# Order of the opening's projection chunks, and the times at which its loads are requested

### What is the reference?

```python
h = rms_norm(x, ln_mix_pre)
proj = einsum('bsd,de->bse', h, w_in)          # the opening works on this
c_q, c_kv, k_r, sb_qkv, q_m, gate_logits = split(proj)
c_q = rms_norm(c_q, q_norm)                    # 384 columns: chunks 0, 1, 2
c_kv = rms_norm(c_kv, kv_norm)                 # 256 columns: chunks 3, 4
# k_r (rotary key): chunk 5; stick-breaking q and k: chunks 6 to 13; memory queries q_m: 14 to 17
q, k, v = from c_q, c_kv and rope(positions)   # latent attention, 8 heads
o_mla = causal_softmax_attention(q, k, v)
o_sb = stick_breaking_attention(sq, sk, sv)
o_mem = memory_cross_attention(q_m, rms_norm(mem) @ w_mem_kv)
x = x + rms_norm(sum(sigmoid(gates_i) * (o_i @ w_branch_out_i)) @ w_out)
h = rms_norm(x); x = x + rms_norm(relu(h @ w_up)**2 @ w_down)
```

### Which lines change?

The opening projects chunks 0, 1, 2, 3, 4, 6 and 7 of block 0, then turns two quarters of block 1, projects chunk 8, and turns the other two. Before, it projected 0, 1, 2, turned one quarter, projected 6, turned one, projected 7 and turned two. The sum of squares for the queries is taken behind chunk (0, 3) and its root comes on ScalarE ahead of the statistics of block 1; the sum for keys and values is taken behind (0, 7). The weights are requested in the new order, four chunks more ahead of the value weights w1v. On SyncE the positions wait for the rows of block 1, the memory rows and the store of block 0's rows for chunk (1, 8), the store of block 1's rows and the second positions for chunk (1, 12). The angle steps stand behind the chunks of block 1 where they stood behind those of block 0.

```diff
--- before.py
+++ after.py
@@ -325,8 +325,8 @@
     LATE = [0, 1, 2, 12, 13, 3, 4, 14, 15, 16, 17, 5]
 
     SECOND = [0, 1, 2, 5, 3, 4]
-    OPENING = [(0, 3), (0, 4)] + [(n, j) for j in range(8, 18) for n in range(2)]
-    SUMQ, SUMKV, SCALE = {(1, 7): 0, (1, 5): 1}, {(1, 8): 0, (1, 4): 1}, {(1, 10): 0, (1, 4): 1}
+    OPENING = [(1, 6), (0, 9), (1, 7), (1, 8), (1, 9)] + [(n, j) for j in range(10, 18) for n in range(2)]
+    SUMQ, SUMKV, SCALE = {(0, 3): 0, (1, 5): 1}, {(0, 7): 0, (1, 4): 1}, {(1, 10): 0, (1, 4): 1}
     for n in range(2, NQ):
         SUMQ[n, 13] = SUMKV[n, 15] = SCALE[n, 5] = n
     PREPS = [("x", 0), ("x", 1), ("m", 0), ("x", 2), ("x", 3), ("x", 4), ("m", 1), ("x", 5), ("x", 6), ("x", 7)]
@@ -360,7 +360,7 @@
 
     def chunks():
 
-        for j in [0, 1, 2, 6, 7, 3, 4] + list(range(8, 18)) + [5]:
+        for j in [0, 1, 2, 3, 4] + list(range(6, 18)) + [5]:
             yield ("pj", int(j > 5), j), d["w1"][j]
         for n in range(NQ):
             if 0 < n < NQ - 1:
@@ -514,13 +514,10 @@
                     yield from rows(("v", n), tb)
 
         def opening():
-            yield from project(0, [0, 1, 2])
-            yield from turn(("x", 1), 4, 2, None, [0])
-            yield from project(0, [6])
-            yield from turn(("x", 1), 4, 2, None, [1])
-            yield from project(0, [7])
+            yield from project(0, [0, 1, 2, 3, 4, 6, 7])
+            yield from turn(("x", 1), 4, 2, None, [0, 1])
+            yield from project(0, [8])
             yield from turn(("x", 1), 4, 2, None, [2, 3])
-            yield from project(1, [6, 7])
             for n, j in OPENING:
                 yield from project(n, [j])
                 if (n, j) in ((1, 15), (1, 16)):
@@ -816,8 +813,9 @@
             e.activation(out=out, in_=out, func=AF.Exp, scale=-0.5).then_inc(s_rq, 1)
 
         def project(n):
-            yield ("fill", pj.at[("sumq", n)][1])
-            root_rows(("sumq", n), 384, rq[:], 1)
+            if n:
+                yield ("fill", pj.at[("sumq", n)][1])
+                root_rows(("sumq", n), 384, rq[:], 1)
             yield ("fill", pj.at[("sumkv", n)][1])
             root_rows(("sumkv", n), 256, rkv[:], 2)
             if n == 0:
@@ -893,6 +891,7 @@
 
         e.wait_ge(c["s_cols"], 16)
         Weave(prepare(("x", 0), 0, -1)).flush()
+        root_rows(("sumq", 0), 384, rq[:], 1)
         Weave(prepare(("x", 1), 0, -1)).flush()
         Weave(side(-1)).flush()
         work = Weave(iter(()))
@@ -1003,7 +1002,7 @@
                         wait(e, s_ost["mem"][p2], 64 * (n // 2))
                     i = e.tensor_copy(out=qm[p2][j - 14][:], in_=z)
                 i.then_inc(pj.free[slot], 1)
-                if n == 0 and j > 5:
+                if n == 1 and j > 5:
                     for _ in itertools.islice(ropes, 2):
                         pass
                 if (n, j) in SCALE:
@@ -1027,17 +1026,14 @@
                 e.tensor_copy(out=sbv[n % NSLOT][:, tb, :], in_=z).then_inc(pj.free[slot], 1)
 
         def opening():
-            yield from project(0, [0])
+            yield from project(0, [0, 1, 2, 3, 4])
             scaled(("x", 1), 2, -1)
-            yield from project(0, [1])
+            yield from project(0, [6])
             scaled(("x", 1), 4, -1, 2)
-            yield from project(0, [2])
-            yield from second_turned([0])
-            yield from project(0, [6])
-            yield from second_turned([1])
             yield from project(0, [7])
+            yield from second_turned([0, 1])
+            yield from project(0, [8])
             yield from second_turned([2, 3])
-            yield from project(1, [6, 7])
             for n, j in OPENING:
                 yield from project(n, [j])
                 if (n, j) == (1, 13):
@@ -1323,11 +1319,11 @@
         load_chunks(order[0:2])
         e.wait_ge(s_xs[3], 16)
         load_chunks(order[2:NW])
-        load_chunks(order[NW:10])
+        load_chunks(order[NW:14])
         load_rows("w1v", None)
         g1, g3, g6 = WORDER[("uq", 0, 2)] - 1, WORDER[("pj", 3, 6)], WORDER[("pj", 7, 6)]
         a = WORDER[("mk", 1, 0)]
-        load_chunks(order[10:g1 + 4])
+        load_chunks(order[14:g1 + 4])
         load_memory_rows()
         load_chunks(order[g1 + 4:g3])
         for i in range(16):
@@ -1406,11 +1402,14 @@
             e.wait_ge(s_xs[tb], 16)
         for tb in range(4):
             load_tile(("x", 1), tb)
+        e.wait_ge(s_xx[3], 16)
         for q in range(2):
             load_pos(q)
-        store_rows(0)
+        e.wait_ge(pj.full, pj.at[("pj", 1, 8)][1])
         for tb in range(2):
             load_tile(("m", 0), tb)
+        store_rows(0)
+        e.wait_ge(pj.full, pj.at[("pj", 1, 12)][1])
         store_rows(1)
         for q in range(2, 4):
             load_pos(q)
```

### What does the profiler show before the change?

One profiled execution on the slowest core, in us unless ns is written; L12 is line 12 of the kernel. 1 busy time (PEld: TensorE's weight loads), 2 busy tenths in 40 slices (PEclk: granted clock), 3 DMA queues, 4 the chain that ended last, 5 costly groups with the idle time before them and its releaser, 6 DMA issues.

```text
span 2962.0 us, 48778 instructions; the slowest of 8 cores (2952.0 to 2962.0 us)
## 1 busy us (share of the span) xinstructions
PE 2749.9 (93%) x15600; PEld 1372.0 (46%) x15600; DVE 1308.0 (44%) x2318; ACT 1689.8 (57%) x2575; POOL 484.7 (16%) x463
## 2 busy tenths in 40 slices
PE   4979898888898889899899999999999999999998
PEld 2433333322433333323344444444666666666665
DVE  5664544544456454543353333335433433433433
ACT  2378898999757899899953333333333333333332
POOL 1101010000010101011134444444200100100100
PEclk8999999999999999999999999999999999999999
DMA  8635375333273436134772222236421121221110
GB/s 175 117 82 101 72 122 87 64 62 64 65 134 71 103 65 96 36 69 72 151 151 94 93 93 93 93 114 207 144 56 37 51 58 37 52 57 37 51 43 29
DMA packets 148640, 251.54 MB, mean 85 GB/s; under 512 B 42736, under 2 KB 82800, under 8 KB 146352
## 3 DMA queue, kind: packets, MB, share of 16 engines
q0 software_dynamic: 56272, 103.01, 21.6%
q1 hardware_dynamic: 92128, 145.41, 16.1%
HBM read 266.56 MB, written 72.22 MB: 114 GB/s over the span
## 4 chain that ended last, share of the span: by engine, by line
PE 74%; ACT 11%; issue 8%; DVE 4%; DMA 2%; POOL 0%; DVEq 0%; SPq 0%; ACTq 0%; POOLq 0%
PE ps L1903 15%; PE ps L1934 15%; PE ps L1594 9%; PE ps L466 6%; PE ps L1598 5%; PE ps L1579 4%; PE ps L702 3%; PE ps L671 3%; ACT t_ef L891 3%; ACT t_aT L871 3%; ACT t_scr L883 2%; PE ps L719 2%; PE ps L715 2%; PE ps L661 2%; PE ps L693 2%
## 5 line engine op out<-in xcount | busy, mean ns | idle before, releaser
L1963 ACT ACTIVATE t_rl<-ps 128x256 bf16<-128x256 f32 x512 | 194.9, 384 | 579.2 <-PE ps L1903 550.4
L1903 PE MATMUL ps<-t_h2T,t_wup 128*128 128x256 bf16 x4096 | 522.8, 273 | 0.0
L1934 PE MATMUL ps<-t_wdn,t_uT 128*128 128x512 bf16 x2028 | 512.6, 379 | 0.0
L1903 PEld LDWEIGHTS ps<-t_h2T,t_wup 128*128 128x128 bf16 x4096 | 400.8, 98 | 145.1
L2033 DVE TENSOR_TENSOR t_uT<-t_rl 128x256 bf16<-128x256 bf16 x512 | 217.9, 433 | 554.2 <-ACT t_rl L1963 540.8
L466 PE MATMUL ps<-t_hT,t_wch 128*128 128x512 bf16 (+1 forms) x1376 | 345.4, 380 | 13.1 <-DMA t_wch<-w 6.3
L891 ACT ACTIVATE t_ef<-ps 128x1024 f32<-128x1024 f32 (+2 forms) x320 | 289.7, 905 | 92.6 <-PE ps L665 67.3
L1594 PE MATMUL ps<-t_hTc,t_wg 128*128 128x512 bf16 x1344 | 317.5, 379 | 0.0
L1638 ACT ACTIVATE t_gt<-ps,t_cols 128x512 f32<-128x512 f32 x168 | 115.3, 687 | 352.8 <-PE ps L1594 352.0
L871 ACT ACTIVATE t_aT<-ps 128x1024 bf16<-128x1024 f32 (+2 forms) x320 | 290.0, 906 | 25.1 <-PE ps L719 25.1
L883 ACT ACTIVATE t_scr<-t_ef 128x1024 bf16<-128x1024 f32 (+2 forms) x320 | 299.9, 937 | 0.0
(11 more groups left out here) (177 smaller groups left out, 3100.3 us busy)
## 6 DMA issues: line engine op xcount, KB each, us to landing
t_wch<-w POOLq DMA_DIRECT2D x132, 256.0 KB, 5.0
t_rx<-x SPq DMA_DIRECT2D x32, 512.0 KB, 8.3
out<-t_rx SPq DMA_DIRECT2D x32, 512.0 KB, 3.3
t_x<-out SPq DMA_DIRECT2D x16, 1024.0 KB, 5.8
out<-t_x SPq DMA_DIRECT2D x15, 1024.0 KB, 4.2
t_og<-oscr SPq DMA_DIRECT2D x8, 1536.0 KB, 12.0
hscr<-t_hT SPq DMA_DIRECT2D x8, 1024.0 KB, 3.9
wupscr<-wup POOLq DMA_DIRECT2D x16, 512.0 KB, 9.7
```

Of the source, the lines that this page charges most:

```text
L1903: m = e.matmul(ps[:, slot, 0:UT], wup[f // 4][:, k, (f % 4) * 128:(f % 4 + 1) * 128], h2T[n % 2][:, k, :], start=k == 0, stop=k == 7)
L1934: m = e.matmul(ps[:, 4 + z, :], uT[j % NU_T][:, tb * 128:(tb + 1) * 128], wdn[f // 4][:, f % 4, half * 512:(half + 1) * 512], start=f == 0 ...
```

### How long did it take before?

| | |
|---|---|
| median of 3 runs | 2963.51 us |
| profiled execution | 2963.66 us, span of the slowest core 2962.0 us |
| granted clock, cores | 0.994 to 0.996 |
| TensorE busy | 2749.9 us (93%) |
| ScalarE busy | 1689.8 us (57%) |
| VectorE busy | 1308.0 us (44%) |
| GpSimd busy | 484.7 us (16%) |

### Did it help?

The kernel needs nearly the same time, 0.42% more.

The changed kernel takes 2975.97 us (median of 21 runs) against 2963.78 us (21 runs) of the kernel before: ratio 1.0042, 95% interval 1.0028 to 1.0056. It is slower by 12 us, clear of noise. Core 5 kept its clock (0.995 before, 0.994 here) and is read in both; its span goes from 2962.0 to 2968.7 us.

A forecast was written before the change was run, and what follows sets the result against it. It took TensorE's waits for data in the first 101 us as the bound, with time won there reaching the end undiminished. Terms 6.2 + 1 - 3 gave a gain of 4 us: 2959.5 us, range 2953 to 2966.

The forecast's parts named there:

- Filling the first hole: TensorE's stand from 28.9 to 39.1 us for the second rows: chunks 3, 4, 6 and 7 fill it, gaining 6.2 us.
- It stands about 3 us: After chunk (1,12), TensorE waits for the second half's positions, requested only then: a loss of 3 us.
- the lead: At the wait for the second positions, free banks let TensorE run some 5 us ahead.
- The landing: Second positions after their request: 11.9 us in the median, a little less in an emptier queue, here behind a 1 MB store.
- Net gain there 1: Weight chunks in the opening: the 3.4 us wait goes, but chunk 10 comes at 61 for 58.5; 1 us gained.
- The way to the other side: Positions land 15 us late and weights queue behind moved loads: 8 us more, 2967 us; slower by over 2%: chance 0.01.

### Why was the prediction wrong?

The forecast was 2959.5 us, a gain of 4; the kernel became 12 us slower, 2975.97 against 2963.78 us.

**The main cause.** The change puts requests of SyncE behind later chunks, into a stretch of full DMA engines. With the new order of chunks kept and all of SyncE's requests put back to their old places, the kernel took 2959.8 us, 16 us less. What TensorE meets first is the rotary positions of the second half. They are now requested only when chunk 12 of the second block is done, behind a 1 MB store. VectorE's next step needs them and holds the PSUM banks until they land: 13.5 us after the request on core 5, and TensorE stands 11.2 us there (9.7 to 13.1 on the eight cores). With only those positions late it took 2962.7 us (one execution; the mean core span is 7 us longer than with everything early), and TensorE waited 4.6 to 7.2 us at that place. With the old order kept and only the second store and the positions late, it took 2970.9 us.

**Filling the first hole: right in the mechanism, and the size came out by luck.** The prediction let chunks 3, 4 and 6 to 8 run while TensorE had stood 10.2 us for the second rows, and counted 6.2 us of gain there and 1 from the weights. The hole did fill, chunk 4's weights came nearly in time as counted (TensorE waited 0.6 us), and the statistics of the second rows end at 39.3 us (39 predicted). On core 5 the change ends chunk 14 of the first block at 79.25 us (73.91 plus 5.34), and before it ended at about 86.2, three chunks of 1.75 us ahead of the turning that starts at 91.5. That is 7 us ahead, right before the new wait eats it. But it is another sum. The last eviction frees TensorE at 51.2 us, 2.0 later than before (49.17), where 0.4 was counted; the turnings of 43 to 49.5 us, behind a wait of 3.9 us, ran at a granted clock of 0.50 to 0.59. That leaves under 5 of the 6.2 us. The waits for weights behind it are 3.2 us for 3.4. Nearly 3 us come from a term that was not in the sum: before, TensorE ran slower behind its two later waits, at a clock of 0.50 to 0.52 at first, and took 5.04 us for two chunks and 19.11 for ten. In the new order two chunks take 3.61, and with SyncE's requests early ten take 17.67.

**"It stands about 3 us" for the positions: wrong, and the step that failed.** The wait was foreseen, at the right chunk and with the right engine, and so was the lead: 5 us predicted, 5.7 measured (73.6 to 79.25). The landing was the mis-sized term. The text named a median of 11.9 us and then counted as if it were 8; by that median the wait should have been 7. The median itself mixes two things. In the kernel before, the four first position loads, requested from 17 us on, took 16.2 us in the median, and the four others, requested at 49 to 66 us, 6.3 (DMA issues of 16 to 30 and of 30 to 80 us, core 5):

```profile
t_posis<-pos SPq DMA_DIRECT2D x4, 128.0 KB, 16.2
```
```profile
t_posis<-pos SPq DMA_DIRECT2D x4, 128.0 KB, 6.3
```

Neither was measured in the traffic that the change itself moves there: 5.4 MB in 24 us in place of 2.9 MB. And two small terms were left out: 1.3 us in which the store and the positions are requested (73.6 to 74.9), and 2.0 us for the angle step and the eviction behind the landing (88.4 to 90.42). On core 5 the wait is then 1.3 + 13.5 + 2.0 - 5.7, or 11.1 us. The Trainium skill, page "DMA: Bandwidth & Descriptors", section "Issuing engines are not separate DMA queues", says that requests of sync and gpsimd engines end on the same 16 DMA engines and interleave. This case agrees: the same position loads, requested at 70 to 75 us, landed in 13.5 us with stores, memory rows and value weights around them, in 9.9 ahead of the store, in 7.8 with the rest early, and in 5.8 in the old order.

**What a wait costs behind its end: left out.** After the 11.2 us the next three chunks took 6.7 us in place of the 5.3 that the three ahead of the wait took. The granted clock was 0.56 from 82 to 90 us, 0.50 in the first 1.6 us behind the wait (the lower of the two levels, 1.2 GHz), 0.69 in the next 2 and 1.00 from 94 on. That is 1.4 us more. So on core 5: 7.0 won, 11.2 and 1.4 lost, 5.6 in all, and the first matmul with value weights starts at 106.5 us in place of 101.0.

**"Net gain there 1" from the weights: wrong in sign.** Waits for weights rose from 3.4 to 4.8 us on core 5. The value weights, moved behind chunk 14, no longer hold up chunk 11, but the memory rows and the first store, now requested near 59 us, fall on chunk 12: it takes 11.0 us to land and TensorE waits 2.5, where with SyncE's requests early it took 5.9 and was not waited for. With the positions requested early and the rest of the change kept, chunk 15 took 21.3 us to land, waits for weights rose to 13.4 us in the mean of four cores, and the kernel took 2970.4 us. With all of SyncE's requests early they came to 6.3, most of it at chunk 4 and its neighbours in the first hole. So putting the positions right does not repair the change; the second wait lies behind the first. What the later requests bought, about 3 us at chunk 4, is less than either.

**The way to the other side** was named (positions 15 us late, weights queueing behind the moved loads) but priced at 8 us over the forecast, 2967 us, and the range ended at 2966. It is what came, and it cost twice that. Both halves follow from the same lines of the diff.

**Open.** The mean start of the value rows moved by 7.8 us on the six cores that kept their clock, the mean span by 10.4. Where the other 2.6 us go was not settled. Of the 14.4 us by which the value rows start later than with all of SyncE's requests early (106.9 for 92.5), the positions alone give 5.7 and the second store alone 3.0; how the other 5.7 split between the first positions, the memory rows and the first store was not tried.

### What carries over to other kernels?

When a change postpones loads to free the DMA engines at one place, add up the bytes that they then share the new place with, and look for the first reader of each in the program order of its engine: a reader that sits between evictions turns a late load into a TensorE stall once the banks are full. A landing time read from the old schedule says little there: look at which stretch it was read in. And repair the whole group: with the first late load cured, the next one in the same crowd takes over.

### What did the runs show of the hardware?

- The landing of the same kind of load (four of 128 KB) went from 5.8 to 14.8 us by what else was under way, and the longest of these cost the least: requested at 59 to 61 us, they held TensorE up by 0.2 us on core 5; requested at 74, 13.5 us cost 11.2. I had expected the 1 MB store in front to make most of the landing. Taking it away gave 3.6 us (9.9 for 13.5), but with the store in front and an emptier stretch it was 5.8 us.
- A 256 KB weight chunk, 6.1 us in the median of 58 to 86 us in the new order with everything early, took 21.3 us in the crowd.
- Waits don't add up: positions requested ahead of the store leave 6.1 us of waiting for evictions and 4.6 for weights, whereas positions still earlier leave 0.1 and 13.4. While TensorE waits for one load, the others go on landing: in the change chunk 15, requested at about 68 us and 20.6 us on its way, was not waited for at all.
